# Differential attention without the division by the first softmax sum, with the norm's epsilon scaled to match

**Profiler page.** The page is one execution under the profiler, slowest core; times in us unless marked ns, Lnnn a source line. Parts: engine busy times, 40 slices in busy tenths (PEclk is TensorE's granted clock), DMA queues, the critical chain, the costliest instruction groups (busy, mean ns, idle before and its releaser), DMA issues.

```text
span 1704.3 us, 24223 instructions
## 1 busy us (share of the span) xinstructions
PE 1621.4 (95%) x8307; PEld 1341.7 (79%) x8307; DVE 986.6 (58%) x1646; ACT 838.9 (49%) x1506; POOL 521.8 (31%) x582
## 2 busy tenths in 40 slices
PE   4999999999999989999999999999999999999998
PEld 3788888878878877777777877777777788888898
DVE  6702675775775667777777777777776200224313
ACT  5324555654664644655555555555564323445412
POOL 3232133242151143233333233332311222333560
PEclk9999999999999999999999999999999999999999
DMA  5031122031221140302121211212121556523332
GB/s 172 24 122 28 38 87 62 25 98 49 62 86 38 50 124 20 75 19 69 31 62 37 58 40 43 55 37 62 37 63 61 209 172 213 202 80 98 123 100 100
DMA packets 138472, 133.37 MB, mean 78 GB/s; under 512 B 5225, under 2 KB 120490, under 8 KB 137394
## 3 DMA queue, kind: packets, MB, share of 16 engines
q1 hardware_dynamic: 131762, 115.88, 23.4%
q10 hardware_dynamic: 6656, 16.78, 2.5%
HBM read 94.86 MB, written 29.39 MB: 73 GB/s over the span
## 4 chain that ended last, share of the span: by engine, by line
PE 54%; DVE 19%; ACT 13%; issue 12%; DMA 1%; DVEq 1%; ACTq 0%; SPq 0%
PE ps L693 38%; PE ps L977 5%; PE ps L701 5%; DVE negmax L1416 3%; ACT probs L1882 2%; ACT aT_split L1887 2%; PE ps L883 2%; DVE aT_split L1421 2%; PE ps L875 1%; ACT num L1782 1%; DVE state_f L1273 1%; ACT w_split L1576 1%; DMA v_f<-in_x 1%; DVE sigmoid_work L1108 1%; ACT sigmoid_work L1591 1%
## 5 line engine op out<-in xcount | busy, mean ns | idle before, releaser
L693 PE MATMUL ps<-xn_split,w_split 128*128 128x512 f32 x4224 | 1029.2, 400 | 1.3 <-ACT v_f L1583 0.9
L693 PEld LDWEIGHTS ps<-xn_split,w_split 128*128 128x128 f32 x4224 | 788.5, 189 | 184.3 <-issue 1.3
L595 POOL TENSOR_TENSOR w_split<-w_raw,w_split 128x256 fp32r<-128x256 f32 x384 | 312.8, 845 | 1007.1 <-ACT w_split L1576 1006.5
L1882 ACT ACTIVATE probs<-ps,negmax 128x1024 f32<-128x1024 f32 x128 | 143.1, 1118 | 135.0 <-DVE negmax L1416 135.0
L1416 DVE TENSOR_REDUCE negmax<-ps 128x1 f32<-128x1024 f32 x128 | 150.2, 1214 | 5.6 <-PE ps L875 5.6
L1421 DVE TENSOR_TENSOR aT_split<-ps,aT_split 128x512 fp32r<-128x512 f32 x128 | 88.5, 691 | 109.9 <-ACT aT_split L1887 108.9
L875 PE MATMUL ps<-k_stack,q_stack 128*128 128x512 f32 x512 | 135.7, 407 | 7.1 <-DMA k_stack<-k_stack 7.0
L875 PEld LDWEIGHTS ps<-k_stack,q_stack 128*128 128x128 f32 x512 | 92.4, 191 | 25.9 <-DMA k_stack<-k_stack 5.7
L883 PE MATMUL ps<-ident,mix 128*128 128x128 f32 x512 | 80.1, 279 | 31.0 <-DVE aT_split L1421 22.6
L883 PEld LDWEIGHTS ps<-ident,mix 128*128 128x128 f32 x512 | 57.6, 140 | 62.8 <-DVE aT_split L1421 42.6
L701 PEld LDWEIGHTS ps<-aT_split,va_split 128*128 128x128 f32 x768 | 95.0, 191 | 10.4 <-issue 6.9
(11 more groups left out here) (232 smaller groups left out, 1782.6 us busy)
## 6 DMA issues: line engine op xcount, KB each, us to landing
w_raw<-in_w_in SPq DMA_DIRECT2D x80, 512.0 KB, 4.2
k_stack<-k_stack SPq DMA_DIRECT2D x16, 512.0 KB, 4.1
spill_a<-o_split SPq DMA_DIRECT2D x32, 256.0 KB, 2.9
h_split<-spill_m SPq DMA_DIRECT2D x8, 1024.0 KB, 6.9
qk_f<-spill_g SPq DMA_DIRECT2D x16, 512.0 KB, 3.4
xn_split<-spill_a SPq DMA_DIRECT2D x8, 1024.0 KB, 6.1
spill_g<-qk_f ACTq DMA_DIRECT2D x12, 512.0 KB, 2.6
w_argument<-m_rows SPq DMA_DIRECT2D x8, 512.0 KB, 5.2
```

Of the source, the lines that this page charges most:

```text
L595: lo = pool.tensor_tensor(wsp[b][:, 1, ks_], raw[b][:, ks_], wsp[b][:, 0, ks_].bitcast(F32), ALU.subtract)
L693: mm = pe.matmul(ps[:, half, :], wsp[b][:, wl, k, :], moving[:, xl, k, cols], start=(k == 0 and n == 0), stop=(k == KT - 1 and n == 2))
L1882: act.activation(pr[:, c], ps[:, 2 + 2 * c:4 + 2 * c, :].rearrange("p b k -> p (b k)"), ACT.Exp, bias=nmax[:, b, c:c + 1], accum_out=den[: ...
```

**Old kernel.**

- Time, median of 3 runs: 1707.0 us (1704.08 to 1707.34)
- The profiled execution's own time: 1706.22 us
- Its span in the profile: 1704.3 us
- TensorE matmul busy: 1621.4 us, 95%
- VectorE busy: 986.6 us, 58%
- ScalarE busy: 838.9 us, 49%
- GpSimd busy: 521.8 us, 31%
- TensorE busy in 980 to 1100 us (attention): 112.76 of 120 us
- Mean granted TensorE clock: 0.993

**Reference program.**

```python
    def block(qblk):
        s = jnp.einsum('bhcqd,bhckd->bhcqk', qblk, k).astype(jnp.float32) * scale
        p = jax.nn.softmax(s, axis=-1)
        a = p[:, :, 0] - lam * p[:, :, 1]
        return jnp.einsum('bhqk,bhke->bhqe', a, v.astype(jnp.float32))
...
def _rmsnorm(x, g):
    xf = x.astype(jnp.float32)
    y = xf * lax.rsqrt(jnp.mean(xf * xf, axis=-1, keepdims=True) + EPS)
    return (y * g.astype(jnp.float32)).astype(x.dtype)
...
    o = _diff_attention(aq, ak, av, lam)
    o = _rmsnorm(o, a_norm_g).astype(jnp.float32) * (1.0 - lam_init)
```

**Patch.** The first component's exponentials e0 (sum d0) and the second's e1 (sum d1) were mixed as e0/d0 - lam * e1/d1, in two passes. Now the mix is e0 - lam * (d0/d1) * e1, in one pass: every row is d0 times as large. The row norm divides that out, if its epsilon is multiplied by d0 squared. ScalarE writes a 128x128 diagonal matrix of d0 squared for each block (the identity, squared with the scale d0), VectorE scales the squares of the output by 1/(AV * EPS), GpSimd adds the diagonal matrices to the squares, and the same matmul with ones as before then sums both; the Ln has the scale EPS and no bias. GpSimd's additions (`o_sum`) are put into its sequence of splits and ropes; in the last head and behind it they stand between splits.

```diff
-        a_mix = signal("a_mix", 32)
+        a_mix = signal("a_mix", 24)
+        a_dd = signal("a_dd", 8)
+        a_osum = signal("a_osum", 4)
...
+            def o_sum(h, n):
+
+                pool.wait_ge(a_osq.sem, a_osq.after(h, n))
+                pool.wait_ge(a_dd.sem, a_dd.after(h, 2 * n + 1))
+                at = 2 * (n % 2)
+                pool.tensor_tensor(osq[:], osq[:], dd[:, at:at + 2].rearrange("p b j -> p (b j)"),
+                                   ALU.add).then_inc(a_osum.sem, 1)
+
+            def a_tiles(h, first):
+
+                split_weights(G_A, 4, h, 0)
+                if not first:
+                    o_sum(h - 1, 2)
+                split_weights(G_A, 4, h, 1)
+                if not first:
+                    o_sum(h - 1, 3)
+                split_weights(G_A, 4, h, 2)
+                rope(h + 1, 0)
+                o_sum(h, 0)
+                split_weights(G_A, 4, h, 3)
+                rope(h + 1, 2)
+                o_sum(h, 1)
...
-            with pool.Fori(0, AH - 1) as h:
-                with_rope(G_A, 4, h, 0, h + 1)
-            with pool.Fori(0, (G_O - G_GL) // 2) as c:
+            a_tiles(0, True)
+            with pool.Fori(1, AH - 1) as h:
+                a_tiles(h, False)
+            for j in range(4):
+                split_weights(G_GL, 0, 0, j)
+                o_sum(AH - 2 + j // 2, (j + 2) % 4)
+            for j in range(2):
+                split_weights(G_G, 0, 0, j)
+                o_sum(AH - 1, j + 2)
+            with pool.Fori(1, (G_O - G_G) // 2) as c:
...
             def squares(h, n):
 
-                pe.wait_ge(a_osq.sem, a_osq.after(h, n))
+                pe.wait_ge(a_osum.sem, a_osum.after(h, n))
                 pe.matmul(ps[:, 7, 2 * P:4 * P], ones[:], osq[:], start=True, stop=True).then_inc(a_ss.sem, 1)
...
-                dve.reciprocal(rden[:, 0], den[:, b]).then_inc(a_mix.sem, 1)
-                dve.wait_ge(a_mix.sem, a_mix.after(h, 4 * q))
-                dve.tensor_scalar(rden[:, 1, 0:1], rden[:, 0, 1:2], neglam[:], None, ALU.mult).then_inc(a_mix.sem, 1)
+                dve.reciprocal(rden[:, 0:1], den[:, b, 1:2]).then_inc(a_mix.sem, 1)
+                dve.wait_ge(a_mix.sem, a_mix.after(h, 3 * q))
+                dve.scalar_tensor_tensor(rden[:, 1:2], rden[:, 0:1], den[:, b, 0:1], neglam[:], ALU.mult,
+                                         ALU.mult).then_inc(a_mix.sem, 1)
                 if q >= 2:
                     dve.wait_ge(a_tr.sem, a_tr.after(h, round_of(q - 2, 1)))
-                dve.tensor_scalar(am[b][:], pr[:, 0], rden[:, 0, 0:1], None, ALU.mult).then_inc(a_mix.sem, 1)
-                dve.wait_ge(a_mix.sem, a_mix.after(h, 4 * q + 2))
-                dve.scalar_tensor_tensor(am[b][:], pr[:, 1], rden[:, 1, 0:1], am[b][:], ALU.mult,
+                dve.wait_ge(a_mix.sem, a_mix.after(h, 3 * q + 1))
+                dve.scalar_tensor_tensor(am[b][:], pr[:, 1], rden[:, 1:2], pr[:, 0], ALU.mult,
                                          ALU.add).then_inc(a_mix.sem, 1)
...
             def o_square(h, n):
                 dve.wait_ge(a_of.sem, a_of.after(h, n))
-                dve.tensor_tensor(osq[:], of[:], of[:], ALU.mult).then_inc(a_osq.sem, 1)
+                dve.scalar_tensor_tensor(osq[:], of[:], 1.0 / (AV * EPS), of[:], ALU.mult, ALU.mult).then_inc(a_osq.sem, 1)
...
+            def den_squared(h, q):
+
+                n = q // 2
+                act.wait_ge(a_exp.sem, a_exp.after(h, 2 * q))
+                if not (is_zero(h) and n < 2):
+                    act.wait_ge(a_osum.sem, a_osum.after(h, n - 2))
+                act.activation(dd[:, q % 4], ident[:], ACT.Square, scale=den[:, q % 2, 0:1]).then_inc(a_dd.sem, 1)
...
-                act.activation(ors[:], ps[:, 7, 2 * P:4 * P], ACT.Ln, bias=eps[:], scale=1.0 / AV).then_inc(a_rs.sem, 1)
+                act.activation(ors[:], ps[:, 7, 2 * P:4 * P], ACT.Ln, scale=EPS).then_inc(a_rs.sem, 1)
...
                 exps(h, 0)
+                den_squared(h, 0)
...
                     if q + 1 < ST:
                         exps(h, q + 1, (1,))
+                        den_squared(h, q + 1)
```

More of the change, by code:

```diff
@@ L247, in hybrid_block @@
         den = sb("den_a", [P, 2, 2], at=a_scope)
-        rden = sb("rden", [P, 3, 2], at=a_scope)
+        rden = sb("rden", [P, 2], at=a_scope)
+        dd = sb("den_squared", [P, 4, P], at=a_scope)
         of = sb("o_f32", [P, 2 * P], at=a_scope)
@@ L645, in _ @@
             pool.sem_inc(rope_done, 6)
-            with pool.Fori(0, AH - 1) as h:
-                with_rope(G_A, 4, h, 0, h + 1)
-            with pool.Fori(0, (G_O - G_GL) // 2) as c:
+            a_tiles(0, True)
[8 more added lines that the diff above has]
+            with pool.Fori(1, (G_O - G_G) // 2) as c:
                 for j in range(2):
-                    split_weights(G_GL, 2, c, j)
+                    split_weights(G_G, 2, c, j)
             def split_out(n, j):
@@ L888, in mix_round @@
                 if i == 0:
-                    pe.wait_ge(a_mix.sem, a_mix.after(h, 4 * q + 3))
+                    pe.wait_ge(a_mix.sem, a_mix.after(h, 3 * q + 2))
                 a_round(h, round_of(q, i), [am[q % 2][:, k * P:(k + 1) * P] for k in range(4 * i, 4 * i + 4)])
@@ L1878, in exps @@
                 if q > 0 and 0 in comps:
-                    act.wait_ge(a_mix.sem, a_mix.after(h, 4 * q - 1))
+                    act.wait_ge(a_mix.sem, a_mix.after(h, 3 * q - 1))
                 for c in comps:
```

**Effect.** Slower: a run takes 4.8% more time than it did.

The changed kernel took 1784.7 us (1783.5 to 1792.5, four runs), the one before 1705.5 us beside it: a ratio of 1.048 with a 95% interval of 1.046 to 1.050, 79 us slower. The forecast had the sign right, but the time lies 33 us above its 1752 us and 19 us above the upper end of its range, 1766 us.

A forecast was written before the change was run, and what follows sets the result against it. The prediction took TensorE to set the pace in the eight attention heads. From 1707 us it added 55 us of waits behind the rope and took off 10 us saved: 1752 us, between 1737 and 1766.

The forecast's parts named there:

- The stand-still: TensorE's first two sums of squares per head wait for GpSimd's rope and addition: about 4.0 and 3.8 us, seven heads.
- the up to 0.7 us taken off for an earlier rope: In heads with a rope, the shorter mix lets it begin up to 0.7 us earlier, cutting waits of 4.6 and 4.3 us.
- the queued projection: TensorE's projection needs nothing of the squares but is queued behind them, so it waits too.
- the last two additions of a head: Sums 2 and 3 come where GpSimd idles, 20.32 us before a split, and cost nothing.
- 7 x 7.8 = 55 us: Time added by TensorE's waits behind the rope in the seven heads that have one.
- The saving: VectorE's removed pass, 48 us, lies mostly off the path; shorter TensorE pauses save 1 to 1.5 us a head, 10 us.
- A few us: ScalarE's added 128x128 square per query block costs at most a few us.
- The other side: TensorE's wait behind the rope is absorbed by an earlier rope and VectorE's pace; 10 us saved, 1697 us; faster 0.03.

**Why the prediction was partly right.**

**The main cause.** The kernel became 79 us slower because the first two of the four additions that GpSimd now makes in each head stand behind the rope (the rotary embedding of the next head's q and k) in its program order, and TensorE's matmul for the sum of squares waits for them with the next projection half, 24 matmuls, queued behind it. In the seven heads with a rope TensorE stood still 14 times for 3.1 to 4.4 us, 52.2 us in all, and its granted clock then fell to half, which cost another 23.5 us. With the additions moved between the two halves of the rope the same kernel took 1713.2 us against 1704.1 before, and with nothing but that wait added to the kernel before it took 1779.3 us. So the cause is shown from both sides.

**The stand-still: right in its mechanism, its size in part by luck.** The forecast read the end of the rope and the place of the squares off the kernel before and took 4.0 and 3.8 us a head, 55 us in seven heads. Measured were 4.36 and 3.12 us in most heads, 52.2 us in all. That the sum came so close is in part luck, since the first is longer and the second shorter than forecast. At the first, the up to 0.7 us taken off for an earlier rope did not come: the rope began 4.47 us ahead of the transposes that precede the squares in the kernel before, and 4.50 us ahead in the changed one. That the queued projection would not get past the squares, and that the last two additions of a head would cost nothing, held as well: the squares behind those two have no wait in the heads with a rope.

**The clock: missing, and the step that failed.** The sum counted only the standing still, "7 x 7.8 = 55 us", and priced the work behind it at its usual speed. The trace shows a granted clock of 0.50 behind the stand-stills, half of TensorE's 2.4 GHz, for about 3 to 6 us, and behind each of the 14 the 24 projection matmuls in 7.0 to 8.5 us in place of 5.96. This cost 21.5 us over the 14 halves and 2 us in the squares. The range of the forecast had no room for it: even with nothing saved, its sum is 1762 us. With the stand-stills filled by matmuls that serve nothing, and the wait for GpSimd as it was, the halves took 5.95 us again and the kernel 1766.4 us, 20 us less by the ratios. The Trainium skill describes two speeds in "TensorE: Matmul & The Clock Gate", "Part 1: The HAM clock gate (the "warmup" mystery)": half rate as the default, full rate released by activity. This case's stretches agree, at 0.50 and 1.00, with values between only in stretches that border on one at 0.50.

**The saving: mis-sized.** "1 to 1.5 us a head, 10 us in all" was counted for VectorE's removed pass of 0.744 us. The one-pass mix alone gave 0.9 us in all, between 2.6 us less and 0.9 us more. Without the pass TensorE's pause before the first mix round shrank from 1.20 to 0.56 us, but the next round is set by ScalarE's queue, so that the gain at the first transposes was lost at the second. Elsewhere VectorE was just idle for longer: with the one-pass mix alone its idle time before the low halves of the transposes rose from 109.9 to 132.7 us. (In the changed kernel it is 200.8 us, but most of that comes from TensorE's stand-stills: with the wait alone and the old mix it is 183.5 us.) "A few us" for ScalarE's squares of the first sum was fair, but the forecast's sum left them out: with them added to the one-pass mix the kernel took 2.7 us more by the medians. So the one-pass mix with ScalarE's squares, and without GpSimd's additions and the wait for them, gains nothing (1.0011 with an interval of 1.0001 to 1.0021).

With the clock's 23.5 us added to the forecast and the 10 us of saving taken out, and with the stand-stills and the added 1.3 us before the very last squares as measured, it reads 1707 + 52 + 23.5 + 1.3 = 1784 us.

**The other side.** The forecast's strongest way to a faster kernel, that the wait is absorbed, did not happen: TensorE had only some 4.6 us of pauses in a head, and the part of a head outside the two waits took as long as before, 74.9 against 75.0 us.

**What to carry to other kernels.**

When a result that a busy engine waits for moves to another engine, look at what stands ahead of it in that engine's program order, and place it by the time at which its inputs are ready; here the place was worth 73 us, and with the additions well placed the whole change still cost 9 us. Price a stand-still of TensorE of a few microseconds as the pause plus the slow matmuls behind it, read from the granted clock, and not as the pause alone; here the 14 cost 52.2 us of standing still and 23.5 us behind it. And before counting a pass off an engine as a gain, follow the next wait too: a pause that ends in one engine's result may be followed by one set by another's queue.

**What the runs showed of the hardware.**

- After each of the 14 stand-stills of TensorE of 3.1 to 4.4 us in the changed kernel the 24 matmuls that follow took 1.0 to 2.5 us longer, at a granted clock of 0.50 that lasted about 3 to 6 us. The clock could be down when TensorE came back (0.50 from 1060.9 us on), or go down about a microsecond later (1.00 from 690.0 to 690.5 us, 0.50 from 692 to 695 us). The pauses of up to 1.3 us in the attention heads had no such effect.
- Between these lengths it went both ways. The last squares of the last head waited 2.55 to 2.58 us in three kernels. In the changed kernel the granted clock stayed at 1.00 behind that; with the additions between the halves of the rope it was 0.50 from 1343 to 1344 us, and with the stand-stills filled 0.50 from 1395 to 1397 us.
- It is no fixed price. After stand-stills of 4.36 us the 24 matmuls took 6.98 us in one head and 8.46 us in another of the same execution; with the wait put alone into the kernel before, 13 of 14 stand-stills were followed by slow matmuls, and one of 3.37 us was not.
- Matmuls that compute nothing useful made the kernel 20 us faster by keeping the clock up during a wait that was no shorter.
